# Rotary partner rows fetched by DMAs between SBUF rows instead of a product with a rotation matrix

## The chip, the core and the metric

The kernel runs on one NeuronCore of one Trainium2 chip. It is one program with hand-placed semaphores: TensorE (PE), VectorE (DVE), ScalarE (ACT), GpSimd (POOL) and SyncE (SP) each run their own list of instructions in order. The metric is the device time of the program in microseconds, the median of three runs.

## What is computed

One inference step of a two-layer hybrid backbone on 1024 latent tokens and 128 context tokens. Each layer projects the normalised input into three branches: a gated linear recurrence (A), differential attention (B) and Fourier mixing (C). The change touches branch B alone, and there the rotary step on queries and keys of the latent tokens:

```
q_b = rms_norm(qb.reshape(B, T, H_B, 2, DH_B), qn_g)     # DH_B = 64, H_B = 4 heads
k_b = rms_norm(kb.reshape(B, T, H_B, 2, DH_B), kn_g)
...
def rot(xa, cos, sin):                  # xa: 32 of the 64 channels, nf = 16
    x1, x2 = xa[..., :nf], xa[..., nf:]
    return concatenate([x1 * cos - x2 * sin, x1 * sin + x2 * cos], axis=-1)
out = concatenate([rot(xf[..., :half], cos_r, sin_r), rot(xf[..., half:], cos_c, sin_c)], axis=-1)
...
s = einsum('bqhmd,bkhmd->bhmqk', q_blk, k);  p = softmax(s);  w = p[:, :, 0] - lam * p[:, :, 1]
```

So each channel is multiplied by its cosine, and to it is added its partner, 16 channels up or down, times a sine with a sign. Keys from the cache and context tokens are not rotated.

## The kernel before

Activations lie with channels on the 128 partitions and the 1152 tokens along the free dimension; a head of branch B is 128 channels (two maps of 64). Projections are done in tiles of 384 tokens (`tile`, line 319: 24 products of split fp32 operands), three tiles a block of 128 channels. Weights come by SP, are split by POOL, and stay two blocks ahead. PSUM banks 0 to 2 are handed out in turn by `take` to projections, to the sums of squares (`head_sums`), to the rotation (`rotated`) and to the transposes of the values; a bank is reused when its reader has freed it.

The rotary step of head `h`, operand `m` (0 queries, 1 keys), runs through four engines:
- ACT reads the projection tiles (`read_tile`: squares to `b_qt` or `b_kt`, values to `b_qn` or `b_kn`); PE adds up the squares; ACT makes the reciprocal root (`head_rstd`).
- DVE `normed` scales the values (line 1359, then semaphore `b_qn_s`) and writes values times cosine to `b_q` or `b_k` (line 1366).
- PE `rotated` multiplies the scaled values with the constant matrix `rot_m` (line 468), 512 tokens at a time into two banks.
- DVE `turned` multiplies each bank with the sine (line 1375) into `b_qt` or `b_kt`, then adds that to `b_q` or `b_k` (line 1378) and raises `b_qk`.

ACT then cuts the rotated operands into a high part (`high_parts`, lines 886 to 888), DVE the low part (`low_parts`, lines 1385 to 1389), and the scores of the head can start.

Attention of a head goes through nine query blocks (positions 0 to 8). At a position PE does: scores of map 0 (lines 504, 505); a projection tile that belongs to the next head; two transposes of the weights of the position before (line 517); scores of map 1; the third transpose; small extra work of the next head; the product of the weights before with the values (line 530). The scores of both maps use the same three banks, so each set of scores waits until ACT's exponential has read the one before. ACT does at a position: the exponential of map 0, the read of the projection tile, three copies of transposed weights (line 943), the exponential of map 1 (line 936), extra work of the next head, the read of the output. DVE does the maximum of each score set (line 1407) and the weights (lines 1413 to 1418). The extra work for the next head's rotary step sits at fixed positions: `normed` at 3 (queries) and 5 (keys), `rotated` at the same two after the third transpose, `turned` at 4 and 6. This holds for three heads in each layer. Head 0 of a layer has its step ahead of the attention, between its own projection tiles (the rows from `project(l, ("B", 0, 0))` on PE and `first_head` on ACT).

Of the kernel before, what the change touches and what calls it, by code (L numbers as in the profile page):

```python
# [94 lines left out]
def mixer_kernel(nc, x_in, w_full, w_half, ada_w, params, squares, masks, rope, dft_t, dft_c,  # L95
# [121 lines left out]
    with ctx:  # L217
        ps = ctx.enter_context(nc.psum_tensor("ps", [P, 8, 512], F32))

        def sem(name):  # L220
# [23 lines left out]
        b_sc, b_max, b_exp, b_w, b_tr, b_ev = (  # L244
            sem(n) for n in ("b_scores", "b_max", "b_exp", "b_weights", "b_ring_done", "b_ring_free"))
        b_os_s, b_ors_s, b_oz_s, b_done = (sem(n) for n in ("b_o_squares", "b_o_rstd", "b_silu", "b_done"))
        y_out, y_in = sem("y_stored"), sem("y_loaded")
        c_zs_s, c_done = sem("c_silu"), sem("c_done")
        y_hi_s, y_lo_s = sem("y_hi_ready"), sem("y_lo_ready")
# [36 lines left out]
        def seat(*key):  # L286
            return seats[key][0]
# [19 lines left out]
        def _(pe):  # L307
# [152 lines left out]
                    pe.matmul(ps[:, bank, 0:TILE], head_ones, (b_kt if m else b_qt)[:, cols_of(t)],  # L460
                              start=True, stop=True).then_inc(tile_done[bank], 1)

            def rotated(l, h, m):

                pe.wait_ge(b_qn_s, (l * HEADS + h) * 2 + (m + 1))
                for i in range(2):
                    bank = take(l, "rot", h, m, i)
                    pe.matmul(ps[:, bank, :], rot_m, (b_kn if m else b_qn)[:, i * 512:(i + 1) * 512],  # L468
                              start=True, stop=True).then_inc(tile_done[bank], 1)

            def values_turned(l, h):

                pe.wait_ge(b_vt_s, l * HEADS + h + 1)
# [16 lines left out]
            def attention(l, h):  # L490
                a = l * HEADS + h
                ring = a * RING

                def scores(pos, m):
                    i, s = BLOCKS[pos], a * 18 + 2 * pos + m
                    if pos == 0:
                        pe.wait_ge(b_lo, a * 2 + (m + 1))
                        pe.wait_ge(b_hi, a * 6 + 3 * (m + 1))
                    if s:
                        pe.wait_ge(b_exp, s)  # L500
                    for t in range(1 if i == CTX else NT):
                        ks = slice(T, T + P) if i == CTX else cols_of(t)
                        o = ps[:, 3 + t, 0:ks.stop - ks.start]
                        pe.matmul(o, b_qs[:, m, i * P:(i + 1) * P], b_kh[:, m, ks], start=True, stop=False)  # L504
                        mm = pe.matmul(o, b_qs[:, m, i * P:(i + 1) * P], b_kl[:, m, ks], start=False, stop=True)  # L505
                    mm.then_inc(b_sc, 1)

                def transposed(pos, g):
                    nonlocal ring
                    i = BLOCKS[pos]  # L510
                    if g == 0:
                        pe.wait_ge(b_w, a * CH + (pos + 1))
                    if ring > 1:
                        pe.wait_ge(b_ev, ring - 1)
                    for c in range(1 if i == CTX else 3):
                        kt = 3 * g + c
                        mm = pe.transpose(ps[:, 6 + ring % 2, c * P:(c + 1) * P],  # L517
                                          b_e0[pos % 2][:, kt * P:(kt + 1) * P], ident)
                    mm.then_inc(b_tr, 1)
                    ring += 1  # L520

                def values(pos):
                    nonlocal ring
                    i = BLOCKS[pos]
                    if pos == 0:
                        pe.wait_ge(b_vtok, a * 3 + 3)
                        pe.wait_ge(b_cache_v, 16 * a + 16)
                    pe.wait_ge(b_ev, ring)
                    for kt in range(1 if i == CTX else CH):
                        mm = pe.matmul(ps[:, 6 + ring % 2, 0:P], b_v[:, CH if i == CTX else kt, :], b_wt[:, kt, :],  # L530
                                       start=(kt == 0), stop=(kt == CH - 1 or i == CTX))
                    mm.then_inc(b_tr, 1)
                    ring += 1

                for pos in range(CH):
                    before = 0 if pos == 0 else 1 if BLOCKS[pos - 1] == CTX else 3
                    scores(pos, 0)
                    if pos == 0 and h:
                        output_sums(l, h - 1)
                    what, t = FIRST_GAP[pos]  # L540
                    tile(l, gap_block(h, what), t)
                    if before:
                        transposed(pos - 1, 0)
                    if before == 3:
                        transposed(pos - 1, 1)
                    scores(pos, 1)
                    if before == 3:
                        transposed(pos - 1, 2)
                    if pos in SECOND_GAP:
                        what, t = SECOND_GAP[pos]  # L550
                        tile(l, gap_block(h, what), t)
                    if h + 1 < HEADS:
                        if pos == 2:
                            head_sums(l, h + 1, 0)
                        if pos == 3:
                            rotated(l, h + 1, 0)
                        if pos == 4:
                            head_sums(l, h + 1, 1)
                        if pos == 5:
                            rotated(l, h + 1, 1)  # L560
                    if before:
                        values(pos - 1)
                for g in range(3):
                    transposed(CH - 1, g)
                values(CH - 1)
                if h + 1 < HEADS:
                    values_turned(l, h + 1)
                assert ring == (a + 1) * RING
# [34 lines left out]
            for l in range(DEPTH):  # L603
# [5 lines left out]
                head_sums(l, 0, 0)  # L609
                tile(l, ("B", 0, 1), 1)  # L610
                tile(l, ("B", 0, 1), 2)
                rotated(l, 0, 0)
                tile(l, ("B", 0, 2), 0)
                head_sums(l, 0, 1)
                tile(l, ("B", 0, 2), 1)
                rotated(l, 0, 1)
                tile(l, ("B", 0, 2), 2)
                values_turned(l, 0)
                if l == 0:
# [66 lines left out]
        def _(act):  # L686
# [159 lines left out]
            def read_tile(l, h, what, t):  # L846
# [8 lines left out]
                elif h + 1 == HEADS:  # L855
                    act.activation(c_u["qkv".index(what)][:, cols_of(t)], src, ACT.Copy)\
                       .then_inc(free(l, name, t), 1)
                elif what == "v":
                    ins = act.activation(b_vt[:, cols_of(t)], src, ACT.Copy).then_inc(free(l, name, t), 1)
                    if t == NT - 1:  # L860
                        act.drain()
                        act.sem_inc(b_vt_s, 1)
                else:
                    raw, square = (b_qn, b_qt) if what == "q" else (b_kn, b_kt)
                    if what == "q" and t == NT - 1 and l * HEADS + h + 1:
                        act.wait_ge(b_kv_out, 32 * (l * HEADS + h + 1))
                    act.activation(square[:, cols_of(t)], src, ACT.Square).then_inc(b_raw_s, 1)
                    act.activation(raw[:, cols_of(t)], src, ACT.Copy).then_inc(free(l, name, t), 1)

            def head_rstd(l, h, m):  # L870
                for t in range(NT):
# [3 lines left out]
                    act.drain()  # L875
                    act.activation((b_kt if m else b_qt)[:, cols_of(t)], (b_kt if m else b_qt)[:, cols_of(t)],
                                   ACT.Exp, scale=-0.5).then_inc(b_rs_s, 1)

            def high_parts(l, h, m):

# [41 lines left out]
            def attention(l, h):  # L922
# [37 lines left out]
                for pos in range(CH):  # L960
# [8 lines left out]
                    read_tile(l, h, *FIRST_GAP[pos])  # L969
                    for g in range(before):  # L970
                        weights_read(pos - 1, g)
                    exponentials(pos, 1)
                    if pos in SECOND_GAP and pos < 8:
                        read_tile(l, h, *SECOND_GAP[pos])
# [27 lines left out]
            def first_head(l):  # L1002
# [8 lines left out]
                head_rstd(l, 0, 0)  # L1011
                read_tile(l, -1, "k", 1)
                read_tile(l, -1, "k", 2)
                read_first_value(l, 0)
                head_rstd(l, 0, 1)
                read_first_value(l, 1)
                read_first_value(l, 2)
                act.wait_ge(b_qn_s, a * 2 + 2)
                act.dma_start(k_out[l, 0], b_kn[:, T_LAT:T]).then_inc(b_kv_out, 16)
                act.dma_start(v_out[l, 0], b_vt[:, T_LAT:T]).then_inc(b_kv_out, 16)  # L1020
# [138 lines left out]
        def _(dve):  # L1159
# [209 lines left out]

            def turned(l, h, m):  # L1370
                rs, dst = (b_kt, b_k) if m else (b_qt, b_q)
                for i in range(2):
                    cs = slice(i * 512, (i + 1) * 512)
                    dve.wait_ge(*done(l, "rot", h, m, i))
                    dve.tensor_tensor(rs[:, cs], ps[:, seat(l, "rot", h, m, i), :], b_rope[:, 1, cs],
                                      ALU.mult).then_inc(free(l, "rot", h, m, i), 1)
                dve.drain()
                dve.tensor_tensor(dst[:, 0:T_LAT], dst[:, 0:T_LAT], rs[:, 0:T_LAT], ALU.add).then_inc(b_qk, 1)
                dve.drain()
# [197 lines left out]
def rope_tables():  # L1577
# [3 lines left out]
    row, colm = (tok // GRID_W).astype(np.float32), (tok % GRID_W).astype(np.float32)  # L1581
    ang = np.concatenate([row[None, :] * inv[:, None]] * 2 + [colm[None, :] * inv[:, None]] * 2, axis=0)
    ang = np.concatenate([ang, ang], axis=0)
    return np.ascontiguousarray(np.stack([np.cos(ang), np.sin(ang)], axis=1).astype(np.float32))


def dft_tables():
# [79 lines left out]
```

## Time and profile before

| | before |
|---|---|
| median of 3 runs | 3419.44 us (3416.6 to 3421.2) |
| the profiled execution, its own time | 3427.76 us |
| its span, first to last instruction | 3425.9 us |
| mean granted TensorE clock | 0.969 of full speed |
| PE busy | 3163.4 us, 92% |
| DVE, ACT, POOL busy | 38%, 31%, 20% |
| DMA | 182.58 MB, 53 GB/s in the mean |

The profile is of one execution. PE's busy time is from start to modelled end, and matmuls overlap, so the time that PE takes for a series is read from the start of one to the start of the next. "ACTq" rows are the issue of a DMA by ACT's instruction queue, apart from ACT's arithmetic; how long after the issue the data has landed stands in its own row.

### The profile page before, as it was taken

What the parts mean: (1) busy time and instruction counts of PE and PEld (TensorE: products, weight loads), DVE (VectorE), ACT (ScalarE), POOL (GpSimd) and SP (SyncE); (2) the same over time, 40 slices, a digit from 0 to 9 for tenths busy, and PEclk for the clock granted to TensorE, in tenths of its full rate; (3) what the DMA queues carried; (4) which work ended last, traced back from release to release, by engine and by line L of the source; (5) the groups of instructions that cost most, each with busy time, mean ns of one, the idle gap of its engine ahead of it and who ended that gap; (6) DMA issues with size and microseconds to landing.
All of it is one profiled execution on the core that took longest, in us unless ns stands there. A gap on an engine that the chain in (4) does not pass through costs nothing.

```text
span 3425.9 us, 43875 instructions
## 1 busy us (share of the span) xinstructions
PE 3163.4 (92%) x18496; PEld 3000.2 (88%) x18496; DVE 1295.7 (38%) x1769; ACT 1074.4 (31%) x2022; POOL 689.9 (20%) x404
## 2 busy tenths in 40 slices
PE   5799888999999999999988988989999999999999
PEld 1388888898888999999988888979888899999999
DVE  1253455365555211221235345535556431012121
ACT  1332333455554310110123333245656432011010
POOL 0021111111111123333231111111111112323332
PEclk9899999999999999999999999999999999999999
DMA  8311001100000111211330100010000020121131
GB/s 324 118 31 35 29 29 33 43 26 28 29 15 32 69 38 44 68 45 39 129 120 27 35 29 27 34 49 22 28 29 22 26 75 28 44 68 47 38 109 70
DMA packets 52115, 182.58 MB, mean 53 GB/s; under 512 B 5584, under 2 KB 12752, under 8 KB 49232
## 3 DMA queue, kind: packets, MB, share of 16 engines
q1 hardware_dynamic: 28800, 92.29, 8.6%
q10 hardware_dynamic: 23120, 87.49, 6.7%
q8 instruction: 147, 2.41, 0.3%
q14 instruction: 48, 0.39, 0.0%
HBM read 149.35 MB, written 30.41 MB: 52 GB/s over the span
## 4 chain that ended last, share of the span: by engine, by line
PE 79%; DVE 9%; ACT 5%; DVEq 3%; issue 2%; ACTq 1%; DMA 1%
PE ps L319 59%; PE ps L530 3%; PE ps L373 3%; PE ps L504 2%; PE ps L505 2%; PE ps L421 2%; PE ps L517 2%; DVE a_at L1291 1%; DVE stat L1407 1%; DVEq L1283 1%; DVE b_qs L1387 1%; DVE a_q L1280 1%; PE ps L586 1%; PE ps L468 1%; ACT a_at L808 1%
## 5 line engine op out<-in xcount | busy, mean ns | idle before, releaser
L319 PE MATMUL ps<-h_hi,w_hi 128*128 128x384 f32 x3648 | 1252.0, 343 | 73.9 <-DVE h_lo L1237 25.8
L319 PE MATMUL ps<-h_hi,w_lo 128*128 128x384 f32 x3648 | 1235.0, 339 | 0.0
L319 PE MATMUL ps<-h_lo,w_hi 128*128 128x384 f32 x3648 | 1234.4, 338 | 0.0
L319 PEld LDWEIGHTS ps<-h_hi,w_hi 128*128 128x128 f32 x3648 | 698.5, 191 | 86.5 <-issue 85.1
L679 POOL CAST w_hi<-w_raw 128x1024 fp32r<-128x1024 f32 x200 | 197.2, 986 | 2694.4 <-PE ps L319 2689.2
L319 PEld LDWEIGHTS ps<-h_hi,w_lo 128*128 128x128 f32 x3648 | 698.2, 191 | 2.0 <-issue 1.0
L319 PEld LDWEIGHTS ps<-h_lo,w_hi 128*128 128x128 f32 x3648 | 696.8, 191 | 0.0
L681 POOL TENSOR_TENSOR w_lo<-w_raw,w_hi 128x1024 fp32r<-128x1024 f32 x200 | 492.5, 2463 | 16.0
L1074 ACT ACTIVATE m_g<-ps 128x384 f32<-128x384 f32 x144 | 70.7, 492 | 763.7 <-PE ps L319 754.1
L1407 DVE TENSOR_REDUCE stat<-ps 128x1 f32<-128x1152 f32 (+1 forms) x144 | 177.8, 1235 | 267.1 <-PE ps L505 267.1
L1489 DVE TENSOR_TENSOR m_p<-ps,m_g 128x384 f32<-128x384 f32 x96 | 53.5, 558 | 476.3 <-PE ps L319 476.3
L319 PE MATMUL ps<-y_lo,w_hi 128*128 128x384 f32 x576 | 192.4, 334 | 0.0
L319 PE MATMUL ps<-y_hi,w_hi 128*128 128x384 f32 x576 | 192.4, 334 | 0.0
L319 PE MATMUL ps<-y_hi,w_lo 128*128 128x384 f32 x576 | 192.4, 334 | 0.0
L530 PEld LDWEIGHTS ps<-b_wt,b_v 128*128 128x128 f32 x1168 | 138.9, 192 | 33.5 <-ACT b_wt L943 24.5
L504 PE MATMUL ps<-b_kh,b_qs 128*128 128x384 f32 (+1 forms) x400 | 145.5, 364 | 23.9 <-DVE b_kl L1389 14.4
L421 PE MATMUL ps<-a_q,a_km 128*128 128x128 f32 x1008 | 146.5, 304 | 16.6 <-ACT a_km L779 16.3
L421 PEld LDWEIGHTS ps<-a_q,a_km 128*128 128x128 f32 x1008 | 137.1, 208 | 27.8 <-ACT a_km L779 25.6
L530 PE MATMUL ps<-b_wt,b_v 128*128 128x128 f32 x1168 | 145.1, 277 | 17.4 <-ACT b_wt L943 17.4
L505 PE MATMUL ps<-b_kl,b_qs 128*128 128x384 f32 (+1 forms) x400 | 134.9, 337 | 0.0
L936 ACT ACTIVATE b_ea<-ps,stat 128x1152 f32<-128x1152 f32 (+1 forms) x72 | 81.3, 1129 | 150.3 <-DVE stat L1407 150.3
L1489 DVE TENSOR_TENSOR X<-ps,m_g 128x384 f32<-128x384 f32 x48 | 26.8, 558 | 257.5 <-PE ps L319 257.5
(218 smaller groups left out, 3558.8 us busy)
## 6 DMA issues: line engine op xcount, KB each, us to landing
w_raw<-in_w_full SPq DMA_DIRECT2D x152, 512.0 KB, 3.5
ada_slabs<-in_ada_w ACTq DMA_DIRECT2D x16, 1536.0 KB, 7.9
w_raw<-in_w_half SPq DMA_DIRECT2D x48, 256.0 KB, 2.6
x_res<-x_keep ACTq DMA_DIRECT2D x16, 576.0 KB, 8.1
out_x_new<-X ACTq DMA_DIRECT2D x16, 576.0 KB, 2.8
X<-in_x_t ACTq DMA_DIRECT2D x1, 4608.0 KB, 18.2
x_keep<-X ACTq DMA_DIRECT2D x1, 4608.0 KB, 13.3
y_keep<-X ACTq DMA_DIRECT2D x8, 576.0 KB, 3.0
```

Source lines behind the costliest of these rows:

```text
L319: mm = pe.matmul(ps[:, bank, 0:TILE], w[:, slot, k, :], r[:, k, cols_of(t)], start=(k == 0 and i == 0), stop=(k == kt - 1 and i == 2))
L373: mm = pe.matmul(ps[0:2, n, :], cond[:, k, :], slabs[:, s % 6, n * 512:(n + 1) * 512], start=(k == 0), stop=(k == KD - 1))
L421: mm = pe.matmul(o, a_km[:, lev % 2, cs], both_ways(a_q2, c, 1 << lev), start=True, stop=True)
L504: pe.matmul(o, b_qs[:, m, i * P:(i + 1) * P], b_kh[:, m, ks], start=True, stop=False)
L505: mm = pe.matmul(o, b_qs[:, m, i * P:(i + 1) * P], b_kl[:, m, ks], start=False, stop=True)
L530: mm = pe.matmul(ps[:, 6 + ring % 2, 0:P], b_v[:, CH if i == CTX else kt, :], b_wt[:, kt, :], start=(kt == 0), stop=(kt == CH - 1 or i == ...
L679: pool.tensor_copy(w_hi[:, slot, 0:kt, :], raw).then_inc(w_hi_done, 1)
L681: pool.tensor_tensor(w_lo[:, slot, 0:kt, :], raw, w_hi[:, slot, 0:kt, :].bitcast(F32), ALU.subtract).then_inc(w_split, 1)
L936: act.activation(dst, src, ACT.Exp, bias=stat[:, pos % 3, m:m + 1], accum_out=stat[:, pos % 3, 2 + m:3 + m]).then_inc(b_exp, 1)
L1074: act.activation(m_g[:, t, :], seen(l, ("G", br, j), t), ACT.Sigmoid)\
L1407: dve.tensor_reduce(stat[:, pos % 3, m:m + 1], src, AX.X if ctx_block else AX.XY, ALU.max, negate=True).then_inc(b_max, 1)
L1489: dve.tensor_tensor(dst, seen(l, name, t), m_g[:, t, :], ALU.mult).then_inc(free(l, name, t), 1)
```

## The change

The product with `rot_m` is left out. In its place ACT issues, for each head and operand, eight DMAs inside SBUF. Each carries 16 partitions by 1024 tokens (64 KB): the rows `r` to `r+15` of `b_qt` (`b_kt`) become the partner rows of `b_qn` (`b_kn`). The sine table now carries the sign. DVE's `turned` waits for the semaphore of the DMAs, multiplies `b_qt` in place with the sine in one instruction of 1024 tokens, and adds as before. There are 16 DMAs a head and 128 in all. ACT's first read of the next values (`b_vt` lies on the storage of `b_qn`) waits for the DMAs of the queries.

```
     attention, PE                          first head, PE
-    if pos == 3:                           tile(l, ("B", 0, 1), 2)
-        rotated(l, h + 1, 0)          -    rotated(l, 0, 0)
     ...                                    ...
-    if pos == 5:                      -    rotated(l, 0, 1)
-        rotated(l, h + 1, 1)               tile(l, ("B", 0, 2), 2)
```
```
+            def rotate(l, h, m):                                   # ACT
+                src, dst = (b_kn, b_kt) if m else (b_qn, b_qt)
+                act.wait_ge(b_qn_s, (l * HEADS + h) * 2 + (m + 1))
+                for r in range(0, P, 16):
+                    act.dma_start(dst[r:r + 16, 0:T_LAT], src[r ^ 16:(r ^ 16) + 16, 0:T_LAT]).then_inc(b_rot[m], 16)
...
                     for g in range(before):
                         weights_read(pos - 1, g)
+                    if h + 1 < HEADS and pos in (3, 5):
+                        rotate(l, h + 1, pos // 4)
                     exponentials(pos, 1)
...
                 read_tile(l, -1, "k", 2)
+                rotate(l, 0, 0)
                 read_first_value(l, 0)
                 head_rstd(l, 0, 1)
                 read_first_value(l, 1)
                 read_first_value(l, 2)
+                rotate(l, 0, 1)
...
             def turned(l, h, m):                                   # DVE
                 rs, dst = (b_kt, b_k) if m else (b_qt, b_q)
-                for i in range(2):
-                    cs = slice(i * 512, (i + 1) * 512)
-                    dve.wait_ge(*done(l, "rot", h, m, i))
-                    dve.tensor_tensor(rs[:, cs], ps[:, seat(l, "rot", h, m, i), :], b_rope[:, 1, cs],
-                                      ALU.mult).then_inc(free(l, "rot", h, m, i), 1)
+                dve.wait_ge(b_rot[m], (l * HEADS + h + 1) * 128)
+                dve.tensor_tensor(rs[:, 0:T_LAT], rs[:, 0:T_LAT], b_rope[:, 1, :], ALU.mult)
                 dve.drain()
```

The lists of instructions show where the pieces stand. Line numbers of the changed kernel are some 4 to 13 lower. In each row the semaphores that the instruction waits for stand in brackets.

ACT in attention, head 0 of a layer at position 3 (`b_wt` are the three copies of transposed weights, `b_eb` is the exponential of map 1, `b_os` and `b_o` the read of the output). Before, and then now:

```order
L943 ACTIVATE b_wt<-ps 128x384 [waits b_ring_done] x3
L936 ACTIVATE b_eb,stat<-ps,stat 128x1152 [waits b_weights,b_max]
L954 ACTIVATE b_os<-ps 128x128 [waits b_ring_done]
L956 ACTIVATE b_o<-ps 128x128
L936 ACTIVATE b_ea_92,stat<-ps,stat 128x1152 [waits b_max]
L859 ACTIVATE b_vt<-ps 128x384 [waits tile_done0]
```
```order
L939 ACTIVATE b_wt<-ps 128x384 [waits b_ring_done] x3
L873 DMA b_qt<-b_qn 16x1024 [waits b_normed]
L873 DMA b_qt<-b_qn 16x1024 x7
L932 ACTIVATE b_eb,stat<-ps,stat 128x1152 [waits b_weights,b_max]
L950 ACTIVATE b_os<-ps 128x128 [waits b_ring_done]
L952 ACTIVATE b_o<-ps 128x128
L932 ACTIVATE b_ea_92,stat<-ps,stat 128x1152 [waits b_max]
L848 ACTIVATE b_vt<-ps 128x384 [waits b_rotated_q,tile_done0]
```

The eight DMA issues stand between the third copy and the exponential of map 1, and the read of the first value tile has one more semaphore to wait for.

PE at the same position (line 517 is the third transpose, 530 the product with the values, 504 the next position's scores). Before, and then now:

```order
L517 MATMUL ps<-sq_c,b_ea_92 128x128 [waits b_ring_free]
L517 MATMUL ps<-sq_c,b_ea_92 128x128 x2
L468 MATMUL ps<-b_qn,sq_c 128x512 [waits tile_free1,b_normed]
L468 MATMUL ps<-b_qn,sq_c 128x512 [waits tile_free2]
L530 MATMUL ps<-b_wt,b_v 128x128 [waits b_ring_free]
L530 MATMUL ps<-b_wt,b_v 128x128 x8
L504 MATMUL ps<-b_kh,b_qs 128x384 [waits b_exp]
```
```order
L510 MATMUL ps<-sq_c,b_ea_92 128x128 [waits b_ring_free]
L510 MATMUL ps<-sq_c,b_ea_92 128x128 x2
L523 MATMUL ps<-b_wt,b_v 128x128 [waits b_ring_free]
L523 MATMUL ps<-b_wt,b_v 128x128 x8
L497 MATMUL ps<-b_kh,b_qs 128x384 [waits b_exp]
```

The two products with the rotation matrix are gone from between the third transpose and the values.

ACT ahead of the first head of a layer, from the last read of the keys on (1030 reads the three value tiles, 873 and 876 are the reciprocal root of the keys before and 862 and 865 now). Before, and then now:

```order
L868 ACTIVATE b_kn<-ps 128x384
L1030 ACTIVATE b_vt<-ps 128x384 [waits b_qk,tile_done2]
L873 ACTIVATE b_kt<-ps,epsc 128x384 [waits tile_done0]
...
L1030 ACTIVATE b_vt<-ps 128x384 [waits tile_done0] x2
L1019 DMA out_k_new<-b_kn 128x128 [waits b_normed]
L1020 DMA out_v_new<-b_vt 128x128
```
```order
L857 ACTIVATE b_kn<-ps 128x384
L873 DMA b_qt<-b_qn 16x1024 [waits b_normed]
L873 DMA b_qt<-b_qn 16x1024 x7
L1030 ACTIVATE b_vt<-ps 128x384 [waits b_qk,tile_done0]
L862 ACTIVATE b_kt<-ps,epsc 128x384 [waits tile_done1]
...
L1030 ACTIVATE b_vt<-ps 128x384 [waits tile_done1]
L1030 ACTIVATE b_vt<-ps 128x384 [waits tile_done2]
L873 DMA b_kt<-b_kn 16x1024 [waits b_normed]
L873 DMA b_kt<-b_kn 16x1024 x7
L1019 DMA out_k_new<-b_kn 128x128 [waits b_normed]
```

The DMAs of the queries stand ahead of the first value read, those of the keys behind the last one, where PE's product stood ahead of the last value tile. The banks move on by the two that the rotation took.

## Rows read from the trace of the kernel before

**Rows 1.** The page: the chain that ended last, its shares of the span by engine.
```profile
PE 79%; DVE 9%; ACT 5%; DVEq 3%; issue 2%; ACTq 1%; DMA 1%
```
**Rows 2.** Timeline, layer 0, position 3: start us, us, engine, line, tile [idle].
```profile
701.15 1.41 DVE L1359 SCALAR_TENSOR_TENSOR b_qn<-b_qn,gq,b_qt 128x1152 f32<-128x1152 f32 x1
...
704.91 0.49 ACT L943 ACTIVATE b_wt<-ps 128x384 f32<-128x384 f32 x1 [0.39 <-PE ps L517]
...
706.16 1.22 ACT L936 ACTIVATE b_eb<-ps,stat 128x1152 f32<-128x1152 f32 x1 [0.76 <-DVE stat L1407]
...
708.35 0.42 PE L504 MATMUL ps<-b_kh,b_qs 128*128 128x384 f32 x1
```
**Rows 3.** Timeline, the last such place, layer 1: ACT's third copy, PE's next scores.
```profile
2602.87 0.49 ACT L943 ACTIVATE b_wt<-ps 128x384 f32<-128x384 f32 x1 [0.78 <-PE ps L517]
...
2606.32 0.42 PE L504 MATMUL ps<-b_kh,b_qs 128*128 128x384 f32 x1
```
**Rows 4.** Timeline, position 2: an exponential, and scores that waited for it.
```profile
696.00 1.22 ACT L936 ACTIVATE b_eb<-ps,stat 128x1152 f32<-128x1152 f32 x1 [1.53 <-DVE stat L1407]
...
697.36 0.44 PE L504 MATMUL ps<-b_kh,b_qs 128*128 128x384 f32 x1 [0.64 <-ACT b_eb L936]
```
**Rows 5.** Timeline, position 6 (no rotation): ACT's copy, exponential, issue; PE's values, scores.
```profile
738.07 0.49 ACT L943 ACTIVATE b_wt<-ps 128x384 f32<-128x384 f32 x1 [0.55 <-PE ps L517]
739.14 1.22 ACT L936 ACTIVATE b_eb<-ps,stat 128x1152 f32<-128x1152 f32 x1 [0.58 <-DVE stat L1407]
739.15 0.34 ACTq L984 DMA_DIRECT2D out_k_new<-b_kn  x1
...
738.62 2.27 PE L530 MATMUL ps<-b_wt,b_v 128*128 128x128 f32 x18 [0.58 <-ACT b_wt L943]
740.65 0.42 PE L504 MATMUL ps<-b_kh,b_qs 128*128 128x384 f32 x1
```
**Rows 6.** DMA issues: one line (ns); eight (timeline); KB, us to landing (page).
```profile
L737 ACTq DMA_DIRECT2D x_keep<-X x1: 389/389/389, 134.1 to 134.1; - x1
...
1668.11 5.00 ACTq L1140 DMA_DIRECT2D x_res<-x_keep  x8
...
b_v<-in_cache_v ACTq DMA_DIRECT2D x8, 64.0 KB, 2.7
out_k_new<-b_kn ACTq DMA_DIRECT2D x8, 64.0 KB, 1.6
```
**Rows 7.** PE behind gaps; a tile; a stretch (us, busy, clock, DMA, GB/s).
```profile
795.18 0.55 PE L517 MATMUL ps<-sq_c,b_ea 128*128 128x128 f32 x3 [1.83 <-ACT b_wt L943]
...
910.55 0.90 PE L517 MATMUL ps<-sq_c,b_ea 128*128 128x128 f32 x3 [2.19 <-ACT b_wt L943]
...
911.45 5.35 PE ps L319 x24
...
910.00:914.00 4.00, 3.45 (x12) 0.57 0.17 38
```
**Rows 8.** Ahead of layer 0's first head: PE's chain; ACT and DVE (timeline).
```profile
635.54 1.72 PE ps L468 x4
...
641.42 1.94 PE ps L460 x6
...
649.24 4.21 PE ps L319 x24
...
635.96 0.48 ACT L868 ACTIVATE b_kn<-ps 128x384 f32<-128x384 f32 x1
...
650.06 1.23 DVE L1378 TENSOR_TENSOR b_k<-b_k,b_kt 128x1024 f32<-128x1024 f32 x1
...
654.07 0.35 ACTq L1019 DMA_DIRECT2D out_k_new<-b_kn  x1
654.45 0.46 ACTq L1020 DMA_DIRECT2D out_v_new<-b_vt  x1
...
657.10 1.27 ACT L886 ACTIVATE b_kh<-b_k 64x1280 fp32r<-64x1280 f32 x1 [0.26 <-issue]
```

More of the change, by code:

```diff
@@ L246, in mixer_kernel @@
         b_os_s, b_ors_s, b_oz_s, b_done = (sem(n) for n in ("b_o_squares", "b_o_rstd", "b_silu", "b_done"))
+        b_rot = [sem(f"b_rotated_{n}") for n in "qk"]
         y_out, y_in = sem("y_stored"), sem("y_loaded")
@@ L461, in head_sums @@
                               start=True, stop=True).then_inc(tile_done[bank], 1)
-            def rotated(l, h, m):
-                pe.wait_ge(b_qn_s, (l * HEADS + h) * 2 + (m + 1))
-                for i in range(2):
-                    bank = take(l, "rot", h, m, i)
-                    pe.matmul(ps[:, bank, :], rot_m, (b_kn if m else b_qn)[:, i * 512:(i + 1) * 512],
-                              start=True, stop=True).then_inc(tile_done[bank], 1)
             def values_turned(l, h):
@@ L554, in attention @@
                             head_sums(l, h + 1, 0)
-                        if pos == 3:
-                            rotated(l, h + 1, 0)
                         if pos == 4:
                             head_sums(l, h + 1, 1)
-                        if pos == 5:
-                            rotated(l, h + 1, 1)
                     if before:
@@ L611, in _ @@
                 tile(l, ("B", 0, 1), 2)
-                rotated(l, 0, 0)
                 tile(l, ("B", 0, 2), 0)
@@ L615, in _ @@
                 tile(l, ("B", 0, 2), 1)
-                rotated(l, 0, 1)
                 tile(l, ("B", 0, 2), 2)
@@ L858, in read_tile @@
                 elif what == "v":
+                    if t == 0:
+                        act.wait_ge(b_rot[0], (l * HEADS + h + 2) * 128)
                     ins = act.activation(b_vt[:, cols_of(t)], src, ACT.Copy).then_inc(free(l, name, t), 1)
@@ L1371, in turned @@
                 rs, dst = (b_kt, b_k) if m else (b_qt, b_q)
-                for i in range(2):
-                    cs = slice(i * 512, (i + 1) * 512)
-                    dve.wait_ge(*done(l, "rot", h, m, i))
-                    dve.tensor_tensor(rs[:, cs], ps[:, seat(l, "rot", h, m, i), :], b_rope[:, 1, cs],
-                                      ALU.mult).then_inc(free(l, "rot", h, m, i), 1)
+                dve.wait_ge(b_rot[m], (l * HEADS + h + 1) * 128)
+                dve.tensor_tensor(rs[:, 0:T_LAT], rs[:, 0:T_LAT], b_rope[:, 1, :], ALU.mult)
                 dve.drain()
@@ L1583, in rope_tables @@
     ang = np.concatenate([ang, ang], axis=0)
-    return np.ascontiguousarray(np.stack([np.cos(ang), np.sin(ang)], axis=1).astype(np.float32))
+    sign = np.where(np.arange(2 * DH_B) % (2 * nf) < nf, -1.0, 1.0)[:, None]
+    return np.ascontiguousarray(np.stack([np.cos(ang), sign * np.sin(ang)], axis=1).astype(np.float32))
 def dft_tables():
```

## The prediction, made before the changed kernel was run

> **What bounds the kernel now.** I read the chain that ended last first. PE holds 79% of it, DVE and ACT 14% together [rows 1]: a microsecond taken from PE counts only where PE goes on at once, and one added to ACT counts only where PE then waits. So the views that decide are the timelines of all engines around the places that change. There are 16 products with the rotation matrix: 12 inside attention (three heads, two operands, two layers) and 4 ahead of the two first heads. Each takes 1.72 us of PE [rows 8], 27.5 us in all, 0.8% of the time. That would be the gain if nothing else stood beside it.
>
> In attention PE's next step after the product is the values of the position before, and then scores that may not begin before ACT's exponential of map 1. The reader should see in the timeline how close these two are. At position 3 ACT begins the third copy at 704.91, the exponential at 706.16, and PE the next scores at 708.35 [rows 2], 3.44 us after the third copy. At the last of the 12 places it is 3.45 [rows 3], and the ten between look alike. When scores do wait for the exponential they start 1.36 us after its start [rows 4]. So here, at 2.19 after it, PE was the late one, by 0.83. At position 6, where no product stands, the scores come 2.58 after the third copy [rows 5]. The product thus hid most of ACT's and DVE's answer time: **taking it away gives 0.85 of its 1.72 us**, and then the exponential and the values end together.
>
> **The change in attention.** Removed: the product. Changed on DVE: one multiplication of 1024 tokens in SBUF in place of two of 512 from PSUM, a position later, where DVE has room; I cost it at nothing. Added on ACT: eight DMA issues between the third copy and the exponential of map 1. Their semaphore wait costs nothing, since DVE has scaled the values from 701.15 on for 1.41 us [rows 2], two microseconds ahead of the third copy. But ACT's queue is in order, so behind the issues stands the exponential, behind it PE's scores.
>
> How long do eight issues take? An issue can run while ACT's arithmetic is busy: one begins 0.01 us after an exponential [rows 5]. So they begin with the third copy's start, not its end. A lone issue takes 0.34 [rows 5], 0.35 [rows 8]; the one right behind it 0.46, 0.03 later [rows 8]; eight in a row took 5.00 [rows 6]. All these move 128 partitions, none 16. The lower bound from rows is 8 x 0.34 + 7 x 0.03 = 2.9, with each follow-up at 0.46 it is 0.34 + 7 x 0.49 = 3.8, and the burst of eight says 5.0. The burst carried 576 KB apiece, nine times ours, so I leave it as the upper end. Between 2.9 and 3.8 no row decides, and I take the middle, B = 3.35.
>
> Then the exponential begins at third copy + B + 0.08 and the scores 1.36 later, at B + 1.44 against 3.44 before: each place loses B - 2.0 = 1.35 us. Times 12: **+16.2 us**. The bounds are +0.9 and +3.0 a place (11 and 36 us). The gain of 0.85 is inside this sum, and break-even is at B = 2.0.
>
> PE's idle gap there also grows. Values end, as modelled, 2.82 after the third copy [rows 5], so the gap is B - 1.38 = 1.97. In attention a gap of 1.83 left the clock alone (the transposes behind it took 0.55). Behind one of 2.19 they took 0.90, the tile 5.35 in place of 4.21 [rows 7, 8], and the stretch shows a granted clock of 0.57, most of it at the lower level of 1.2 GHz in place of 2.4. My gap lies between the two, nearer the first, so the forecast has no fall. A fall would cost 0.35 + 1.14 = 1.5 us each time.
>
> The DMAs land 1.6 (out of SBUF) to 2.7 us (into SBUF) after the issue for 64 KB [rows 6]; I take L = 2.0. In attention that is hidden: DVE's `turned` and ACT's first value read come at position 4, behind another full score set. Contention with the weight loads (53 GB/s in the mean) is put at nothing.
>
> **The change ahead of the first head.** PE loses two products, 3.44 us. Against that:
> - Queries. ACT's last key read begins at 635.96 [rows 8]; the issues end B later, the last lands L after its start, then DVE multiplies and adds (1.23 each [rows 8], about 0.2 between): done at T0 = 638.3 + B + L = 643.65. ACT's first value read waits for this; PE's third sum of squares of the keys (1.94 for three [rows 8]) needs the bank which that read frees. So the next value tile starts at T0 + 0.48 + 0.65 + a hop = T0 + 1.2, and two tiles of 4.2 end at T0 + 9.6 = 653.25. Before they ended at 649.24 + 4.21 = 653.45 [rows 8]: the product's gain is gone.
> - Keys. ACT's issues now stand behind the last value read. The first issue there began 0.62 after the tile's end (654.07 [rows 8]); B, L and DVE's two steps follow (2.66 less the last issue's 0.34). `high_parts` waits for that: start at 650.85 + 2 (B + L), before 657.10 [rows 8]. Loss 2 (B + L) - 6.2 = 4.5 us. PE waits for this step on both sides, so all of it counts. Two layers: **+9.0 us**. With B = 2.9, L = 1.6 it is +2.8 each, with 5.0 and 2.7 +9.2.
>
> Sum: 16.2 + 9.0 = +25 us. The profiled execution took 3427.8 us, so 3453 for a run like it. It was 8.3 us above the median of the runs, so the forecast is 3419.4 + 25 = **3444 us**.
>
> **Rivals.**
> - *Burst and clock (slower still).* With each follow-up at 0.46 (B = 3.8) the gap is 2.4, above the 2.19 at which the clock fell: 12 x (1.8 + 1.5) + 2 x 5.4 = +50, 3469 us. At B = 5.0 and L = 2.7: 12 x 4.5 + 18 = +72, 3492. For it: every series of issues in the trace is slower than its first. Against: eight small DMAs fill queues less.
> - *Cheap issues (faster).* If an issue's time went with the rows it describes, 16 in place of 128, it would be 0.34/8 = 0.04, B = 0.55. The exponential would not be late at all, each place would give 0.84 us, and the first head's step would end about 1.2 us earlier in each layer: 10.1 + 2.4 = -12.5, 3407 us. It decides from B under 2.0, that is below 0.22 an issue. Against: the one issue with eight pieces a partition (`x_keep`, 1024 pieces) took 0.39 against 0.34 for 128 [rows 6, 5], so nearly all of it looks fixed; but no row shows fewer than 128.
> - *In between (no change).* With about 0.22 an issue attention breaks even and the first heads lose 1.5 each: 3422 us.
>
> The Trainium skill ("Perfetto Trace Analysis", section "DMA Instruction — HWDGE (DVE, Sync)") says that a DMA's interval on the issuing engine runs from the wait for the descriptor generator to the end of the generated descriptors, without the data. By that rule alone 16 rows would cost an eighth of 128 and the second rival would hold, 3407 us by its sum; the 0.39 for 1024 pieces speaks for a large fixed part, and no run here shows fewer rows yet. The same notes ("DMA: Bandwidth & Descriptors", section "Issuing engines are not separate DMA queues") call the sequencer's time to start a DMA usually small beside the DMA itself; one issue is 0.34 against 1.6 here, but eight together are 2.9 or more and stand ahead of the exponential.
>
> **How the numbers follow.** Forecast (B from 2.6 to 3.6, few falls of the clock; 3428 to 3452) 0.44; burst and clock (3452 to 3495) 0.30; no change (B near 2) 0.11; cheap issues 0.15. What a measurement of this kernel can tell from no change is about 0.2%, 6.8 us: 3412.6 to 3426.3. Faster is most of the cheap case, 0.14; same 0.11; slower 0.75. For 8 in 10 I leave out the cheap case and the top of the burst case: 3418 to 3484.
>
> **What the changed profile would show.** Line 468 gone. On ACT, a row of eight issues behind the third copy at 12 places, 3.3 us long (2.9: no clock trouble; 3.8: projection tiles of 5.3 us behind it). PE's waits: scores for the exponential, 12 times more, near 2 us each. Ahead of the first heads, the wait for the low part longer by 4 to 5 us. Wrong it would be if issues of 16 rows are much shorter than 0.34, if they don't overlap the third copy, or if ACT's exponential isn't what the scores wait for.

## The result, and the profile after

| | before | after |
|---|---|---|
| median | 3420.18 us (4 runs, 3416.6 to 3421.2) | 3498.51 us (4 runs, 3497.66 to 3500.25) |
| ratio, 95% interval | | 1.023 (1.0214 to 1.0245) |
| the profiled execution, its own time | 3427.76 us | 3500.25 us |
| its span | 3425.9 us | 3498.4 us |
| mean granted TensorE clock | 0.969 | 0.964 |

The change costs 78.3 us, 2.3%. The forecast was +25 us, and the range ended at 3484. The sign was right, the size was not.

In the chain that ended last, the issue of DMAs by ACT's queue now holds 3% in place of 1% [rows 1]:

```profile
PE 77%; DVE 9%; ACT 5%; ACTq 3%; DVEq 3%; issue 2%; DMA 1%
```

At position 3 of layer 0's first head, which [rows 2] showed of before, the timeline of after reads (start us, us, engine, line, tile, idle before and releaser in brackets):

```profile
718.30 0.49 ACT L939 ACTIVATE b_wt<-ps 128x384 f32<-128x384 f32 x1 [0.39 <-PE ps L510]
718.30 5.03 ACTq L873 DMA_DIRECT2D b_qt<-b_qn  x8
718.84 2.27 PE L523 MATMUL ps<-b_wt,b_v 128*128 128x128 f32 x18 [0.58 <-ACT b_wt L939]
...
723.43 1.22 ACT L932 ACTIVATE b_eb<-ps,stat 128x1152 f32<-128x1152 f32 x1 [4.64 <-issue]
...
724.80 0.69 PE L497 MATMUL ps<-b_kh,b_qs 128*128 128x384 f32 x1 [3.68 <-ACT b_eb L932]
...
725.28 0.52 PE L498 MATMUL ps<-b_kl,b_qs 128*128 128x384 f32 x1
```

The first issue starts with the third copy, at 718.30, as the prediction said, but eight of them take 5.03 us. The exponential begins 5.13 after the copy in place of 1.25 [rows 2], PE idles 3.68, and the next scores start 6.50 after the copy in place of 3.44. The idle time put down to "issue" on the exponential's row is ACT standing behind its own DMA issues: no other engine is waited for. Behind the gap a score product takes 0.52 (0.34 in `from_hbm` below), and the stretch of those products has half the granted clock. In this view each row is a stretch, its length, each engine's busy time (instructions), then clock, DMA share, GB/s:

```profile
724.80:727.00 2.20, 2.20 (x7) 2.20 (x8) 2.05 (x4) 0.28 (x2) 0.00 (x0) 0.50 0.04 6
```

PE's waits, in us together, times, longest. First after:

```profile
PE ps L497 <- ACT b_eb L932: 54.0, 20, 4.4
...
PE ps L497 <- DVE b_kl L1386: 30.3, 2, 15.1
...
PE ps L461 <- ACT b_vt L1030: 13.1, 2, 6.9
```

Then before:

```profile
PE ps L504 <- DVE b_kl L1389: 14.4, 2, 7.3
PE ps L504 <- ACT b_eb L936: 9.0, 8, 2.6
```

Twelve more waits for the exponential, 45.0 us together, 3.75 each; and 8.0 more ahead of each first head, where scores wait for the low part of the keys. The third line is a wait that before does not have: ahead of each first head PE's sums of squares wait 6.6 in the mean for the bank that ACT's first value read frees, and that read waits for the DMAs of the queries.

To see where the time goes I set the start of each of the 144 exponentials of after against the same one of before (start after less start before):

| place | shift that is added there |
|---|---|
| ahead of layer 0's first head | +13.4 |
| exponential of map 1 at position 3, six heads | 6 x 3.9 = 23.3 |
| the same, position 4 | 6 x 0.6 = 3.5 |
| the same, position 5 | 4.1 to 4.8, together 25.3 |
| the same, position 6 | 0.3 to 0.6, together 3.2 |
| ahead of layer 1's first head | +10.6 |
| all other places together | -8.0 |
| last exponential of layer 1 | +71.3 |

The two steps of a head cost 9.1 us in most heads, 55.3 in the six; the first heads cost 24.0; 55.3 + 24.0 - 8.0 = 71.3, and the span is 72.5 longer. The 8.0 given back belongs to no step of the change: `first_only` (below), which leaves attention as it was before, gives back 6.6 outside the first heads against the same trace. The profiled execution of before lay 7.6 above the median of its runs in the table, that of after 1.7. Without what is given back the two parts make 79.3, against 78.3 between the medians.

Ahead of layer 0's first head the chain of waits of after runs through both series of DMAs (start us, us, what):

```profile
642.04 3.76 DMA b_qt<-b_qn
645.82 1.23 DVE b_qt L1373
...
665.05 3.99 DMA b_kt<-b_kn
...
669.06 1.23 DVE b_kt L1373
...
671.67 1.28 ACT b_kh L882
```

`high_parts` starts at 671.67 in place of 657.10 [rows 8]. The last DMA of each series lands 3.76 and 3.99 us after its issue begins. A weight load of 512 KB that SP issues in the midst of both series (at 640.38 and 663.66) stands beside them: the DMAs issued ahead of it land in 2.3 to 3.0, the first one behind it in 4.2 and 4.1. In attention it is the same. Such a load falls into the series of position 3, none into that of position 5. Landing of the eight at position 3 and SP's row, then landing of the eight at position 5:

```profile
DMA to landing us min/median/max: 2.3/3.0/4.2
...
720.62 0.33 SPq L652 DMA_DIRECT2D w_raw<-in_w_full  x1
```
```profile
DMA to landing us min/median/max: 2.3/2.3/2.4
```

### The profile page after: what moved, and what is told of

It reads as the page before. It is cut to its first block, busy times and chain, and to the rows that moved or that the text cites. A ratio compares the mean times of both kernels' runs of the same rounds, so it can differ in the third digit from the quotient of the medians.

```text
span 3498.4 us, 43849 instructions
## 1 busy us (share of the span) xinstructions
PE 3153.8 (90%) x18432; PEld 2997.9 (86%) x18432; DVE 1293.2 (37%) x1753; ACT 1073.7 (31%) x2022; POOL 690.0 (20%) x404
## 4 chain that ended last, share of the span: by engine, by line
PE 77%; DVE 9%; ACT 5%; ACTq 3%; DVEq 3%; issue 2%; DMA 1%
PE ps L320 58%; PE ps L523 2%; PE ps L374 2%; PE ps L497 2%; PE ps L498 2%; ACTq L873 2%; PE ps L510 1%; PE ps L422 1%; DVE a_at L1291 1%; DVE stat L1404 1%; ACT b_eb L932 1%; DVEq L1283 1%; DVE b_qs L1384 1%; PE ps L575 1%; DVE a_q L1280 1%
## 5 line engine op out<-in xcount | busy, mean ns | idle before, releaser
L497 PE MATMUL ps<-b_kh,b_qs 128*128 128x384 f32 (+1 forms) x400 | 153.1, 383 | 84.9 <-ACT b_eb L932 54.0
L497 PEld LDWEIGHTS ps<-b_kh,b_qs 128*128 128x128 f32 x400 | 80.5, 201 | 90.8 <-ACT b_eb L932 57.9
L498 PE MATMUL ps<-b_kl,b_qs 128*128 128x384 f32 (+1 forms) x400 | 142.3, 356 | 0.0
```

## The experiments

**The issues on another engine's queue.** If ACT's queue is the cause, the same eight DMAs should cost attention nothing when SP issues them. SP has only weight loads, two blocks ahead. The issues of the first heads move to SP as well (those lines are not shown).

```
-                    if h + 1 < HEADS and pos in (3, 5):          # ACT
-                        rotate(l, h + 1, pos // 4)
...
+                    for h in range(HEADS):                       # SP, ahead of weight load n
+                        for m in range(2):
+                            if n == place[l, ("B", h, m + 1)] + 3:
+                                rotate(l, h, m)
```

> The eight DMAs of each head and operand are issued from SyncE's list instead of ScalarE's, ahead of the load of the weight block that comes three places after the query's (key's) successor, and nothing else is changed. Theory A (the loss is ScalarE's queue: eight issues of 0.61 us stand ahead of the exponential of map 1, and PE's next scores wait for it): the exponential starts 1.1 to 1.25 us after the third copy again, each of the 12 places gives 0.85 us against the kernel before, the first heads lose nothing or gain about 1 us each: 3419 - 10 - 2 = 3407 us, faster than the kernel before. Theory B (the traffic of the copies inside SBUF, or their landing, slows the work itself): the loss stays, 3480 us or more. Theory C (SyncE's weight loads, now behind five microseconds of issues, come late): PE waits for the split weights, 3425 us or more, with waits of the projection line for POOL.

Measured: 3407.68 us against 3420.24, ratio 0.9964 (0.9951 to 0.9977), so 0.4% faster than before. Timeline at position 3:

```profile
703.96 4.95 SPq L649 DMA_DIRECT2D b_qt<-b_qn  x8
...
706.30 0.49 ACT L943 ACTIVATE b_wt<-ps 128x384 f32<-128x384 f32 x1 [0.39 <-PE ps L510]
707.53 1.22 ACT L936 ACTIVATE b_eb<-ps,stat 128x1152 f32<-128x1152 f32 x1 [0.74 <-DVE stat L1404]
```

The issues take as long (4.95), but the exponential comes 1.23 behind the third copy, as before. The shift of the exponentials is -0.80 to -0.86 at each of the twelve places: the 0.85 that the prediction worked out for the removed product. So neither the DMAs' transfer nor their landing costs attention anything; their place in ACT's queue does.

The first heads hardly lose either: 1.4 in layer 0, and 0.7 gained in layer 1, where after has 13.4 and 10.6. The series are as long, but they begin earlier (layer 0, queries and keys):

```profile
631.73 5.00 SPq L649 DMA_DIRECT2D b_qt<-b_qn  x8
...
647.71 4.95 SPq L649 DMA_DIRECT2D b_kt<-b_kn  x8
```

SP issues as soon as DVE has scaled the values. ACT, in after, comes to the queries' issues with its last key read (636.74) and to the keys' only behind its last value read (660.66). So ahead of the first heads, too, much of the loss is the place in ACT's queue.

**Neither product nor DMAs.**

```
-                    if h + 1 < HEADS and pos in (3, 5):
-                        rotate(l, h + 1, pos // 4)
...
-                dve.wait_ge(b_rot[m], (l * HEADS + h + 1) * 128)
```

> Neither the product nor the DMAs: the partner rows are left out (the sine is multiplied with what stands in the buffer, the reciprocal root), and all else stays as in the changed kernel. It prices the removal alone. The prediction's step says that each of the 12 places in attention gives 0.85 of the product's 1.72 us, so 10 us, and the first heads, with no wait for landing, up to 3.4 us each: 3419 - 10 - 7 = 3402 us. If the product was wholly on the path it would be 16 x 1.72 = 27 us, 3392; if wholly covered, 3419.

Measured: 3398.78 us, ratio 0.9938 (0.9921 to 0.9955). Again -0.82 to -0.86 at each place, and 3.7 and 6.0 us less ahead of the first heads. This is what leaving the partner rows out altogether gives in this order of work, so a bound for forms that keep the order: 21 us, 0.6%, in place of the 27.5 us of product time.

**One instruction later.** The issues go behind the exponential of map 1.

```
+                    exponentials(pos, 1)
                     if h + 1 < HEADS and pos in (3, 5):
                         rotate(l, h + 1, pos // 4)
-                    exponentials(pos, 1)
```

> The same eight issues on ScalarE, in attention one instruction later: behind the exponential of map 1 instead of ahead of it; the first heads as in the changed kernel. Theory A (place in the queue): the issues run beside the exponential and the pause behind it, the scores are not late, and the 12 places give 0.85 us instead of losing 4.5 each: 3498 - 12 x 5.3 = 3435 us, the rest being the first heads (about +24 us); with the next exponential of map 0 pushed by 0.3 to 0.9 us at each place up to 3445. Theory B (the traffic, or the count of DMAs): as the changed kernel, 3490 or more.

Measured: 3456.76 us, ratio 1.0111 (1.0096 to 1.0126). The direction was right and the size was missed. At positions 3 and 5 the scores now come as early as without the product (2.6 behind the third copy), but a new wait stands at position 6: DVE's multiplication comes ahead of the maximum of map 1, and the DMAs now land too late for it. Timeline, layer 1:

```profile
2395.59 1.22 ACT L932 ACTIVATE b_eb<-ps,stat 128x1152 f32<-128x1152 f32 x1 [0.57 <-DVE stat L1404]
2395.60 1.16 ACTq L873 DMA_DIRECT2D b_kt<-b_kn  x2
2396.78 4.70 ACTq L873 DMA_DIRECT2D b_kt<-b_kn  x6
...
2403.25 1.58 DVE L1373 TENSOR_TENSOR b_kt<-b_kt,b_rope 128x1024 f32<-128x1024 f32 x1 [2.42 <-DMA b_kt<-b_kn]
2404.90 3.22 DVE L1375 TENSOR_TENSOR b_k<-b_k,b_kt 128x1024 f32<-128x1024 f32 x1
2408.21 1.36 DVE L1404 TENSOR_REDUCE stat<-ps 128x1 f32<-128x1152 f32 x1
2409.60 1.22 ACT L932 ACTIVATE b_eb<-ps,stat 128x1152 f32<-128x1152 f32 x1 [4.20 <-DVE stat L1404]
2410.97 0.69 PE L497 MATMUL ps<-b_kh,b_qs 128*128 128x384 f32 x1 [3.24 <-ACT b_eb L932]
```

DVE waits 2.42 for the landing, its addition then takes 3.22 in place of 1.23 (beside work of POOL, see the last section), PE idles 3.24 and comes back at 0.52 to 0.69 a product. This costs 2.0 to 2.2 us at position 6 and up to 2.7 behind it in layer 1, 0.4 in layer 0. The two first heads, which this edit does not touch, are 21 of the 36 us. A move by one instruction thus trades a wait in ACT's queue for one in DVE's.

**What an issue costs by itself.** Series of eight on ACT at the end of the kernel before, where nothing else runs.

```
+            eight("sb_sb_16x1024", lambda i: rows(slabs, i), lambda i: rows(X, i ^ 1))
+            eight("hbm_sb_16x1024", lambda i: rows(slabs, i), far)
+            eight("sb_hbm_16x1024", lambda i: y_keep[0, 0, 16 * i:16 * i + 16, 0:T_LAT], lambda i: rows(X, i))
+            eight("sb_sb_128x128", lambda i: slabs[:, 1, 128 * i:128 * i + 128], lambda i: X[:, 1, 128 * i:128 * i + 128])
+            eight("hbm_sb_128x128", lambda i: slabs[:, 2, 128 * i:128 * i + 128], lambda i: x_keep[1, :, 128 * i:128 * i + 128])
```

> The kernel before, and behind its last output series of DMAs from ScalarE into dead storage, each series begun when the one before has landed: eight of 16 x 1024 inside SBUF (as in the change), from HBM, to HBM; eight of 128 x 128 inside SBUF (same bytes, eight times the rows) and from HBM; eight of 128 x 1024 and of 64 x 1024 inside SBUF; eight of 16 x 64; then four single ones of 16 x 1024 and four of 128 x 128. If an issue costs by itself whatever it carries, all series run at 0.5 to 0.65 us an issue and singles at 0.34 to 0.6. If it goes with the rows, 16 is an eighth of 128. If with SBUF at both ends, the HBM series are near 0.35. If with being one of many, only the singles are near 0.35. Time 3419 plus some 80 us.

Measured (timeline; the five series stand in the order of the diff, `ada_slabs` and `X` lie in SBUF, `x_keep`, of which `far` takes rows, and `y_keep` in HBM, 64 KB a DMA):

```profile
3418.74 5.12 ACTq L1161 DMA_DIRECT2D ada_slabs<-X  x8
3425.61 3.64 ACTq L1161 DMA_DIRECT2D ada_slabs<-x_keep  x8
3430.97 3.61 ACTq L1161 DMA_DIRECT2D y_keep<-X  x8
3436.20 5.10 ACTq L1161 DMA_DIRECT2D ada_slabs<-X  x8
3442.68 3.73 ACTq L1161 DMA_DIRECT2D ada_slabs<-x_keep  x8
```

Eight issues with SBUF at both ends take 5.1 us, with HBM at either end 3.6 to 3.7; 16 rows of 1024 cost what 128 rows of 128 cost. One issue (min/median/max ns) in the first and in the second series, then in a further one inside SBUF of 16 x 64 elements, 4 KB a DMA:

```profile
L1161 ACTq DMA_DIRECT2D ada_slabs<-X x8: 603/614/629, 3418.7 to 3423.3; - x8
L1161 ACTq DMA_DIRECT2D ada_slabs<-x_keep x8: 340/442/443, 3425.6 to 3428.8; - x8
L1161 ACTq DMA_DIRECT2D ada_slabs<-X x8: 562/611/613, 3471.5 to 3475.9; - x8
```

So it is 0.61 an issue with SBUF at both ends against 0.44, and 4 KB cost what 64 KB cost. Single DMAs inside SBUF, each begun when the one before had landed, took 0.47 to 0.52 an issue. Only with much more data does the price grow: of eight DMAs of 512 KB inside SBUF the first two issues took 0.47 and 0.62, the last four 1.2 to 1.3. The rows of before that the prediction took its price from had HBM at one end: 0.34 and 0.46 [rows 5, 8]. The rule that the prediction set beside them (the Trainium skill, "Perfetto Trace Analysis", section "DMA Instruction — HWDGE (DVE, Sync)": a DMA's interval on the issuing queue covers the making of its descriptors, not the data) does not become a cost by rows here: 16 rows and 128 differ by 0.02 to 0.09 in 3.6 to 5.1 us, so the rival that rested on it falls.

**Four DMAs in place of eight.** The partner rows of the other four groups of 16 partitions are left out.

```
-                for r in range(0, P, 16):
+                for r in range(0, P, 32):
```

> Four of the eight DMAs of each head and operand, in the same place on ScalarE; the partner rows of the other four groups of 16 partitions are left out. Theory A (count of issues at 0.64 us, start to start, on ScalarE's queue): four take 2.55, so the scores come 4.0 us after the third copy, 0.55 later than in the kernel before, and the gap on PE, about 1.2 us, is too short for the clock to fall: 12 x 0.55 = +6.6 us in attention. The first heads lose about 2.5 us less on each of the two operands: 12 + 10 - 4 x 2.5 = +12. Together 3420 + 19 = 3439 us. If the loss went simply with the number of DMAs, half of the 78 us is left: 3459. If the landing decided, four land nearly as late as eight: 3480 or more.

Measured: 3434.46 us against 3420.69, ratio 1.0044 (1.003 to 1.0058). Timeline:

```profile
710.22 2.44 ACTq L873 DMA_DIRECT2D b_qt<-b_qn  x4
712.76 1.22 ACT L932 ACTIVATE b_eb<-ps,stat 128x1152 f32<-128x1152 f32 x1 [2.06 <-issue]
...
714.13 0.45 PE L497 MATMUL ps<-b_kh,b_qs 128*128 128x384 f32 x1 [1.10 <-ACT b_eb L932]
```

Half the DMAs, but attention loses far less than half: 0.5 us at eleven of the twelve places, against 4.5. Cost is not linear in the number of DMAs, since about 2 us of issue are hidden and no fall of the clock follows a gap of 1.10. At the last place (layer 1, third head, position 5) the four issues took 3.21, PE idled 1.86 and the scores came at half clock; it lost 2.8.

**The same eight from HBM.**

```
-                    act.dma_start(dst[r:r + 16, 0:T_LAT], src[r ^ 16:(r ^ 16) + 16, 0:T_LAT]).then_inc(b_rot[m], 16)
+                    act.dma_start(dst[r:r + 16, 0:T_LAT], x_keep[h, r:r + 16, 0:T_LAT]).then_inc(b_rot[m], 16)
```

> All eight DMAs in place, of the same shape and bytes, but read from a buffer in HBM instead of the scaled values in SBUF; so the partner rows are left out and other numbers stand there. Theory A with the price found behind the kernel (an issue with HBM at one end 0.44 us, with SBUF at both ends 0.61): eight take 3.65 in place of 5.1, each place loses 1.6 us and not 3.0, and the gap on PE is about 2.2, so the clock falls at some of them (up to 1.5 each): +19 to +37 us in attention, first heads about +17: 3456 to 3474 us. If an issue in the midst of the work costs the same from either side, as the changed kernel, 3498.

Measured: 3467.78 us, ratio 1.0139 (1.0125 to 1.0153). Timeline, then the stretch of the scores:

```profile
717.34 3.64 ACTq L873 DMA_DIRECT2D b_qt<-x_keep  x8
...
721.08 1.22 ACT L932 ACTIVATE b_eb<-ps,stat 128x1152 f32<-128x1152 f32 x1 [3.26 <-issue]
...
722.44 0.45 PE L497 MATMUL ps<-b_kh,b_qs 128*128 128x384 f32 x1 [2.29 <-ACT b_eb L932]
...
722.72 0.34 PE L498 MATMUL ps<-b_kl,b_qs 128*128 128x384 f32 x1
```
```profile
722.40:724.60 2.20, 2.16 (x12) 2.16 (x13) 2.03 (x4) 0.32 (x2) 0.00 (x0) 1.00 0.55 153
```

Number, rows and bytes are those of the change, only the source is in HBM, and the series shrinks from 5.03 to 3.64, with some 30 us less in the end. At this place a gap of 2.29 leaves the clock at full, and so do gaps of 2.3 to 2.5 at seven others. But at three places, all at position 3, a gap of 2.28 to 2.29 is followed by a fall within the scores, and they lose some 3.2 in place of 1.7; at the last of the twelve PE idles 3.07 and is at half clock at once. The expectation had such falls. In layer 0's second head, whose scores begin at 839.47:

```profile
840.60:841.70 1.10, 1.10 (x5) 1.10 (x4) 1.05 (x1) 0.00 (x0) 0.00 (x0) 0.50 0.00 0
```

With after, these two runs test the prediction's sum for a place, B - 2.0 (loss in us, position 3 of layer 0's first head):

| kernel | B | B - 2.0 | measured | PE's gap, clock behind it |
|---|---|---|---|---|
| `four` | 2.44 | 0.44 | 0.50 | 1.10, full |
| `from_hbm` | 3.64 | 1.64 | 1.70 | 2.29, full |
| after | 5.03 | 3.03 | 4.46 | 3.68, half |

In the last row 3.06 of the 4.46 stand in the scores' start, the other 1.40 come behind it, at half clock.

**The two first heads alone.** The kernel before, with the DMAs in place of the product only ahead of each layer's first head.

```
                 read_tile(l, -1, "k", 2)
+                rotate(l, 0, 0)
                 read_first_value(l, 0)
...
                 read_first_value(l, 2)
+                rotate(l, 0, 1)
```

> DMAs from ScalarE for the two first heads alone, the product with the rotation matrix for the other three heads of each layer. It prices the first heads apart. By the shifts in the changed kernel's trace the first heads cost 12 and 11 us: 3420 + 23 = 3443 us. By the prediction's terms (B 3.35, L 2.0) it would be +9, 3429; with B = 5.0 and L = 2.7, +18, 3438.

Measured: 3446.16 us, ratio 1.0078 (1.0064 to 1.0092): +25.5 us, where the prediction had 9.0 and at most 18. Its chain of waits shows the same two landings, 4.16 and 4.37:

```profile
642.11 4.16 DMA b_qt<-b_qn
...
665.41 4.37 DMA b_kt<-b_kn
```

25.5 and the 55.3 of attention are 80.8, against 78.3 for the whole change: the two parts add up within what the runs can tell.

**Both queues side by side.** SP issues for attention; ahead of the first heads SP and ACT issue four each, ACT straight behind the reciprocal root. Some of the lines that change against `sp_issue`:

```
-                for r in range(0, P, 16):                        # SP
+                for r in range(0, P if h else P // 2, 16):
...
+                second_half(l, 0)                                # ACT: rows 64 to 127
...
+                second_half(l, 1)
```

> As the kernel with the issues on SyncE, and for the first head of each layer the second four of the eight DMAs are issued by ScalarE behind the reciprocal root, beside SyncE's first four. Theory A: ahead of the first heads what ends last is eight issues in a row (5 us) and the landing behind them; in two queues they take half, so each first head's step ends 2 to 4 us earlier: 3408 - 5 = 3403 us. If the two queues share one generator of descriptors, issues of both get longer and nothing is gained: 3408.

Measured: 3404.17 us, ratio to before 0.9952 (0.9938 to 0.9965); that it is also better than `sp_issue` (3407.68) the runs do not settle. Timeline of the first head's queries, ACT and SP:

```profile
630.02 2.77 ACTq L883 DMA_DIRECT2D b_qt<-b_qn  x4
...
630.01 2.48 SPq L649 DMA_DIRECT2D b_qt<-b_qn  x4
...
634.75 1.23 DVE L1381 TENSOR_TENSOR b_qt<-b_qt,b_rope 128x1024 f32<-128x1024 f32 x1 [3.31 <-DMA b_qt<-b_qn]
```

Both queues issue side by side, at 0.62 and 0.69 a DMA, so eight take 2.8 us and the multiplication starts 4.7 after the first issue, against 9.1 in after. The exponentials of layer 0's first head are 3.8 earlier than before.

## Why the prediction was wrong

- **The gain of 0.85 a place: right.** `sp_issue` and `no_partner` show -0.80 to -0.86 at all twelve.
- **Where the issues stand: right.** They overlap the third copy, the exponential stands behind them, PE's scores behind that. The formula B - 2.0 holds at B = 2.44, 3.64 and 5.03.
- **B = 3.35: the step that failed.** It is 5.03. The prediction took the middle between rows of 0.34 and 0.46 an issue, and all of these have HBM at one end; the new DMAs have SBUF at both, and cost 0.61 (`issue_costs`, and 3.64 for the same eight from HBM, so that even for these the middle was low). It had 5.00 among its rows, and set it aside as an upper end because of its size. That row agrees by chance. Its DMAs came out of HBM; six of its eight issues took 0.33 to 0.48 and two 1.17 and 1.01, and the same line's other series, in layer 1, took 3.9 for eight. What made the two long is open; in `issue_costs` issues of 512 KB grow in a series, those of 4 and 64 KB do not. All sixteen issues of that line of before (ns):

```profile
L1140 ACTq DMA_DIRECT2D x_res<-x_keep x16: 326/459/1170, 1668.1 to 3316.7; - x16
```

  With B = 5.03 attention's term, 16.2, becomes 12 x 3.03 = 36.
- **No fall of the clock: wrong, by the same step.** The gap was to be 1.97 and is 3.68. The fall's price, 1.5 us, was right (1.40 measured). That is most of what is left of attention's 55.3.
- **Landing L = 2.0: near away from traffic, wrong where it counts.** In `issue_costs` the same DMAs land in 2.3 to 2.4 us, and in attention the landing is hidden. Ahead of the first heads the last of eight takes 3.8 to 4.0. The prediction put contention with the weight loads at nothing; the rows above point to just these, since the landing jumps from the first DMA behind a load on. No run takes the load away, so the cause is not shown by experiment.
- **First heads, 4.5 each: the formula right, its entries too small.** Keys: first issue 660.66, seven issues to 665.05, landing 3.99, DVE 2.6, so 671.67 for `high_parts`. Two layers gave 24.0 in place of 9.0: with B = 5.0 and L = 3.9 the formula gives 2 x 11.6 = 23.2, and B and L each make about half of the difference. `sp_issue` shows that the formula's price is that of ACT's queue: with series as long on SP the first heads cost next to nothing.
- **The rival "burst and clock" is what happened.** Its upper end, B = 5.0 and a fall at each place, gave 12 x 4.5 + 18 = +72; measured +78.3. It had a chance of 0.30, and the range stopped at 3484, inside that case, short of its end; the measured 3498.5 lies even above its band, 3452 to 3495, since the first heads cost 24.0 and not its 18. "Cheap issues" and "in between" needed B under or near 2.0, which `four` comes near with half the DMAs.

## What to carry to other kernels

A DMA issue is an instruction of the engine that issues it: count the issues, multiply by the price of that kind of DMA (both ends in SBUF or one in HBM), and look at what stands behind them in that queue before looking at the transfer. Take the price from a row of the same kind, and if there is none keep the whole span of rows as the forecast's uncertainty. The same eight DMAs were +78 us on the queue that the scores wait for, and -12.6 us on a queue that has room.

## What was not expected of the hardware

- An issue costs 0.61 us with SBUF at both ends and 0.44 with HBM at one, for 64 KB, whether 16 rows or 128; inside SBUF 4 KB cost the same.
- ACT and SP issue side by side at nearly their full rate each: 2.77 and 2.48 us for four, against 2.44 for four on ACT alone (`four`).
- A gap's length alone does not set the clock. In `from_hbm` it stayed full behind gaps of 2.26 to 2.47 at eight places and fell behind 2.28 to 2.29 at three; it fell behind 1.86 in `four` and 2.19 in before, and did not behind 1.83 there [rows 7].
- DVE's operations of two SBUF operands stretch beside POOL's split of the weights. In `sp_issue` the keys' multiplication took 2.67 in place of 1.23, beside a subtraction on POOL:

```profile
653.64 2.35 POOL L679 TENSOR_TENSOR w_lo<-w_raw,w_hi 128x1024 fp32r<-128x1024 f32 x1
```
```profile
654.40 2.67 DVE L1373 TENSOR_TENSOR b_kt<-b_kt,b_rope 128x1024 f32<-128x1024 f32 x1 [5.26 <-DMA b_kt<-b_kn]
```

POOL ends at 655.99, DVE at 657.07, 1.08 later; for the queries POOL ends at 640.03 and DVE at 641.11, again 1.08 later. It looks as if DVE's work begins only when POOL's is over. The Trainium skill ("SBUF — State Buffer", section "Who interferes with whom") states this: such a DVE instruction and a GpSimd instruction that reads SBUF use one shared port, and the later one waits for the end of the first. The rows agree, also the 3.22 of DVE in `later`, which runs beside a POOL subtraction and again ends 1.08 behind it. In after itself all sixteen multiplications and additions took 1.21 to 1.23, so it is no part of the 78 us.
